# A streaming MoE block: a weight ring of 20 slots, four of them for down weights, and a gather from the unscaled residual rows

**Trace summary.** One profiled execution on the slowest core, in us unless ns is written; L12 is line 12 of the kernel. 1 busy time (PEld: TensorE's weight loads), 2 busy tenths in 40 slices (PEclk: granted clock), 3 DMA queues, 4 the chain that ended last, 5 costly groups with the idle time before them and its releaser, 6 DMA issues.

```text
span 1160.0 us, 13743 instructions
## 1 busy us (share of the span) xinstructions
PE 1069.3 (92%) x5650; PEld 533.2 (46%) x5650; DVE 264.7 (23%) x534; ACT 198.5 (17%) x382; POOL 68.1 (6%) x102
## 2 busy tenths in 40 slices
PE   8999993999999999999898989999999898989896
PEld 7988992743333333333333343333333333333332
DVE  5467453511111111111111131111111111111112
ACT  5455542401000000000000000000000000000002
POOL 2053036000000000000000000000000000000000
PEclk9999996999999999999999979999999999999999
DMA  9974460479999999999999999999999999999994
GB/s 325 386 297 145 157 234 20 164 303 429 428 427 428 429 428 429 428 428 429 429 429 428 428 427 429 427 427 429 427 430 428 429 428 427 431 427 430 428 427 198
DMA packets 43600, 437.25 MB, mean 377 GB/s; under 512 B 5296, under 2 KB 5296, under 8 KB 18992
## 3 DMA queue, kind: packets, MB, share of 16 engines
q1 hardware_dynamic: 42864, 434.71, 89.8%
q0 software_dynamic: 704, 2.10, 0.6%
HBM read 435.75 MB, written 1.05 MB: 377 GB/s over the span
## 4 chain that ended last, share of the span: by engine, by line
PE 59%; DMA 30%; DVE 5%; ACT 3%; POOL 2%; issue 1%; SPq 0%; DVEq 0%; ACTq 0%; POOLq 0%
DMA ring<-in_w_gate_up 28%; PE ps L1303 24%; PE ps L1321 13%; PE ps L1120 8%; PE ps L1288 4%; PE ps L1275 3%; PE ps L1112 3%; ACT act_T L752 1%; PE ps L1343 1%; POOL bias_rest L567 1%; DVE w_low L802 1%; DMA bias_rest<-in_b_gate_up 1%; ACT p_sb L715 1%; DMA g_mix_b<-in_g_mix 1%; PE ps L1309 1%
## 5 line engine op out<-in xcount | busy, mean ns | idle before, releaser
L1303 PE MATMUL ps<-ring,xsT 128*64 128x512 f32 x2048 | 459.1, 597 | 29.2 <-DMA ring<-in_w_gate_up 26.7
L1303 PEld LDWEIGHTS ps<-ring,xsT 128*64 128x64 f32 x2048 | 144.8, 137 | 311.4 <-issue 261.3
L1321 PE MATMUL ps<-ring,act_T 128*64 128x512 f32 x1024 | 226.8, 595 | 22.2 <-ACT act_T L752 22.2
L1321 PEld LDWEIGHTS ps<-ring,act_T 128*64 128x64 f32 x1024 | 71.3, 137 | 155.6 <-issue 134.8
L1008 DVE TENSOR_SCALAR glu<-ps 128x512 f32<-128x512 f32 x32 | 22.1, 692 | 452.2 <-PE ps L1303 452.2
L1120 PE MATMUL ps<-hT,w_high 128*128 128x256 f32 x576 | 108.5, 288 | 0.6 <-DVEq L847 0.4
L749 ACT ACTIVATE sig<-glu 128x512 f32<-128x512 f32 x32 | 20.2, 630 | 511.1 <-DVE glu L1008 511.1
L1017 DVE COPY ys<-ps 64x512 f32<-64x512 f32 x32 | 22.2, 694 | 312.1 <-PE ps L1321 312.1
L802 DVE TENSOR_TENSOR w_low<-ring,w_high 128x512 fp32r<-128x512 f32 x111 | 78.5, 718 | 64.2 <-ACT w_high L624 63.9
L1120 PEld LDWEIGHTS ps<-hT,w_high 128*128 128x128 f32 x576 | 89.3, 191 | 2.0 <-issue 0.9
L1120 PE MATMUL ps<-hT,w_low 128*128 128x256 f32 x288 | 81.4, 283 | 0.0
(11 more groups left out here) (234 smaller groups left out, 588.1 us busy)
## 6 DMA issues: line engine op xcount, KB each, us to landing
ring<-in_w_gate_up SPq DMA_DIRECT2D x128, 2048.0 KB, 29.8
ring<-in_w_down SPq DMA_DIRECT2D x64, 2048.0 KB, 33.2
ring<-in_w_in SPq DMA_DIRECT2D x20, 1024.0 KB, 14.4
ring<-in_w_out SPq DMA_DIRECT2D x4, 1024.0 KB, 5.4
ring<-in_w_conv_o SPq DMA_DIRECT2D x2, 1024.0 KB, 14.1
ring<-in_w_attn_o SPq DMA_DIRECT2D x2, 1024.0 KB, 14.4
x_res<-in_x SPq DMA_DIRECT2D x2, 512.0 KB, 3.7
out<-h_tok SPq DMA_DIRECT2D x4, 256.0 KB, 2.0
```

The source lines that it names most:

```text
L1303: ins = pe.matmul(bank[lo:lo + 64, :], xsT[parity][:, k, stationary], ring[:, u % NSLOT, 512 * g:512 * g + 512], start=(k == 0), stop=(k = ...
L1321: ins = pe.matmul(ps[7][64 * half:64 * half + 64, :], act_T[:, lo:lo + 64], w[:, 512 * half:512 * half + 512], start=(k == 0), stop=(k == ...
```

**Timings so far.**

| what | value |
|---|---|
| median of 3 runs | 1163.41 us (1163.0 to 1164.18) |
| profiled execution: its time | 1161.81 us |
| profiled execution: its span | 1160.0 us |
| TensorE busy | 1069.3 us, 92% of the span |
| VectorE, ScalarE, GpSimd busy | 264.7, 198.5, 68.1 us |
| moved by DMA | 437.25 MB, mean 377 GB/s |
| gate-up products (L1303), down products (L1321) | 459.1 us, 226.8 us busy |

**Reference program.**

```python
D_MODEL = 1024; SEQ = 256; N_EXPERTS = 32; TOP_K = 4; D_FF = 1024      # all float32, one batch
h = rmsnorm(x, g_mix)
cb, cc, cx, q, k, v, fl, gc, ga = split_cols(h @ w_in)
y_conv = short_gated_conv(cb, cc, cx, conv_w) @ w_conv_o
o = forgetting_attention(q, k, v, log_sigmoid(fl + b_f))
mixed = sigmoid(gc) * y_conv + sigmoid(ga) * (o @ w_attn_o)
x = x + mixed @ w_out
h2 = rmsnorm(x, g_ffn)                                 # (256, 1024)
# top 4 of 32 experts by h2 @ w_router + b_router, gates = softmax of the four logits; each expert:
gu = xb @ w_gate_up[e] + b_gate_up[e]                  # w_gate_up[e] is (1024, 2048), 8 MB
x_glu, x_lin = minimum(gu[:, :1024], 7), clip(gu[:, 1024:], -7, 7)
act = x_glu * sigmoid(1.702 * x_glu) * (x_lin + 1)
ys = act @ w_down[e] + b_down[e]                       # w_down[e] is (1024, 1024), 4 MB
x = x + sum over the four experts of gate * ys
out = rmsnorm(x, g_final)
```

**Change tried.** The 16 slots of the ring hold only gate-up weights once the mixer is done, two experts of 8 slots. Four more slots, for the down weights of one expert, lie in buffers of the mixer that are dead by then (`qk`, `v`, `cc`, `ga`, `att`, part of `u`); the tiles of the router and the experts that lay there move to `h`, `w`, `gc`. The load order becomes gate-up 0, gate-up 1, down 0, gate-up 2, down 1, and so on to gate-up 31, down 30, down 31. The tokens are no longer scaled before the gather: `x_res` is gathered, the reciprocal root is multiplied into `pick`, and `g_ffn` is multiplied in by ScalarE as it copies the gathered rows. GpSimd splits the bias before it waits for the conv projection, in `att` instead of `cc`.

```diff
-        for name, size in (("ring", NSLOT * 8), ("x", 8), ("h", 8), ("w", 8), ("hT", 16), ("qk", 8), ("v", 4),
-                           ("cc", 4), ("u", 5), ("gc", 8), ("ga", 8), ("bias", 4), ("att", 6)):
+        for name, size in (("ring", NSLOT * 8), ("qk", 8), ("v", 4), ("cc", 4), ("ga", 8), ("att", 6), ("u", 5),
+                           ("x", 8), ("h", 8), ("w", 8), ("hT", 16), ("gc", 8), ("bias", 4)):
...
-        ring = at("ring", "ring", 0, [P, NSLOT, SLOT])
+        ring = at("ring", "ring", 0, [P, NSLOT + DOWN_USES, SLOT])
...
-        bias_rest = at("bias_rest", "cc", 0, [3 * E, FF])
+        bias_rest = at("bias_rest", "att", 0, [3 * E, FF])
...
         @block.sync
...
+            def wait_for_gate_up(it, j, i):
+
+                if i < 3:
+                    sp.wait_ge(gu_freed, it * (TPB * GU_FREED) + (GU_FREED * j + GU_ROWS * (i + 1)))
                 else:
...
+                    sp.wait_ge(gu_ready, it * TPB + (j + 1))
+
+            def wait_for_down(it, j, q):
+
+                if q == 0:
+                    sp.wait_ge(down_freed, it * (TPB * DOWN_FREED) + (DOWN_FREED * j + 2))
+                else:
+                    sp.wait_ge(down_ready, it * TPB + (j + 1))
+
+            def follow(it, j, gate_up=True):
+
+                if gate_up:
+                    for i in range(4):
+                        wait_for_gate_up(it, j, i)
+                        load_gate_up(it * TPB + (j + 2), j, i)
+                for q in range(2):
+                    wait_for_down(it, j, q)
+                    load_down(it * TPB + (j + 1), q)
+
+            for j in range(2):
+                for i in range(4):
+                    s = gu_slot(j, GU_ROWS * i)
+                    sp.wait_ge(low_ready, max(chunks_done(mixer_uses(s + n)[-1]) for n in range(2)))
+                    load_gate_up(j, j, i)
+            sp.wait_ge(chunk_used, last_chunk(group("ya", 1)) + 1)
+            load_down(0, 0)
+            sp.wait_ge(merged_ready, 4)
+            sp.wait_ge(squares_summed, 2 * NT * 2)
+            sp.wait_ge(logits_ready, 1)
+            load_down(0, 1)
+            with sp.Fori(0, BODIES - 1) as it:
                 for j in range(TPB):
-                    stream_task(it * TPB + j, it, j)
+                    follow(it, j)
+            follow(BODIES - 1, 0)
+            follow(BODIES - 1, 1)
+            follow(BODIES - 1, 2, gate_up=False)
...
         @block.gpsimd
...
             pool.wait_ge(pv_done, PAIRS)
-            pool.dma_start(g_ffn_b[:, :], g_ffn.rearrange("(a n) -> a n", a=1).broadcast_to([P, D]))\
-                .then_inc(gffn_loaded, 16)
-            pool.wait_ge(chunk_used, last_chunk(group("yc", 1)) + 1)
-            pool.dma_start(w_rt[:, :, :], w_router.rearrange("(k p) n -> p k n", p=P)).then_inc(wrt_loaded, 16)
-            pool.dma_start(g_ffn_col[:, :], g_ffn_cols).then_inc(wrt_loaded, 16)
-
             for half in range(2):
                 for piece in range(3):
                     pool.dma_start(bias_rest[E * piece:E * piece + E, :], b_gate_up[:, FF * half:FF * half + FF])\
...
             pool.nop().then_inc(bias_ready, 1)
 
+            pool.wait_ge(chunk_used, last_chunk(group("yc", 1)) + 1)
+            pool.dma_start(w_rt[:, :, :], w_router.rearrange("(k p) n -> p k n", p=P)).then_inc(wrt_loaded, 16)
+            pool.dma_start(g_ffn_col[:, :], g_ffn_cols).then_inc(wrt_loaded, 16)
+            pool.dma_start(g_ffn_row[:, :, :], g_ffn.rearrange("(i p j) -> p i j", p=P, j=GU_ROWS)).then_inc(wrt_loaded, 16)
+
             for half in range(2):
...
-            pool.tensor_tensor(h_tok[:, NT - 1, :], h_tok[:, NT - 1, :], g_ffn_b[:, :], ALU.mult).then_inc(h2_by_pool, 1)
...
         @block.scalar
...
-            act.activation(h_tok[:, NT - 1, :], x_res[:, NT - 1, :], ACT.Copy, scale=rstd[:, 1, NT - 1:NT])\
-               .then_inc(h2_scaled, 1)
...
             def copy_gathered(pair, parity, half, bank=ps[6]):
 
                 act.wait_ge(gathered, pair * 2 + half + 1)
-                act.copy(xsT[parity][:, 4 * half:4 * half + 4, :],
-                         bank[:, :].rearrange("p (k n) -> p k n", k=4)).then_inc(xsT_ready, 1)
+                for k in range(4):
+                    i, j = divmod(4 * half + k, GU_ROWS)
+                    ins = act.activation(xsT[parity][:, 4 * half + k, :], bank[:, P * k:P * k + P], ACT.Copy,
+                                         scale=g_ffn_row[:, i, j:j + 1])
+                ins.then_inc(xsT_ready, 1)
...
         @block.vector
...
-            for t in range(NT - 1):
-                dve.scalar_tensor_tensor(out=h_tok[:, t, :], in0=x_res[:, t, :], scalar=rstd[:, 1, t:t + 1],
-                                         in1=g_ffn_b[:, :], op0=ALU.mult, op1=ALU.mult).then_inc(h2_by_vector, 1)
...
             def make_pick(pair):
 
-                for t, rank_b in enumerate(columns(pair, 0, 1)):
-                    ins = dve.tensor_tensor(pick[:, t, :].rearrange("p (b s) -> p b s", b=2), slots, rank_b, ALU.is_equal)
+                columns(pair, 0, 1)
+                for t in range(NT):
+                    for b in range(2):
+                        ins = dve.tensor_scalar(pick[:, t, CAP * b:CAP * b + CAP], slot_f[:, :], col_now[:, t, 0, b:b + 1],
+                                                rstd[:, 1, t:t + 1], ALU.is_equal, ALU.mult)
                 ins.then_inc(pick_ready, 1)
...
         @block.tensor
...
-                        rows = h_tok[:, t, :].rearrange("p (i c j) -> p i j c", c=P, j=gu_rows)[:, i, j, :]
+                        rows = x_res[:, t, :].rearrange("p (i c j) -> p i j c", c=P, j=GU_ROWS)[:, i, j, :]
...
             def down(it, j):
                 for k in range(KD):
...
+                    if k % DOWN_ROWS == 0:
+                        pe.wait_ge(down_loaded[k // DOWN_ROWS], it * (16 * TPB) + 16 * (j + 1))
                     lo = P * (k % 4) + 64 * (k // 4)
-                    w = in_slot(u, 2)[:, k % 2, :]
+                    w = ring[:, NSLOT + k // 2, :].rearrange("p (k n) -> p k n", k=2)[:, k % 2, :]
```

More of the change, by code:

```diff
@@ L55 @@
 MIXER_USES = 2 * W_IN_GROUPS + 2 + 2 + 4
[L56 to L59, removed]
+GU_USES, DOWN_USES = 8, 4
+GU_FREED, DOWN_FREED = GU_USES - 1, DOWN_USES - 1
+GU_ROWS, DOWN_ROWS = 2, 4
 MASKED = -1e30
@@ L166, in build @@
         square0 = at("square0", "ga", 0, [P, 512])
-        square1 = at("square1", "u", 0, [P, 512])
-        square2 = at("square2", "cc", 0, [P, 512])
+        square1 = at("square1", "att", 0, [P, 512])
+        square2 = at("square2", "w", 0, [P, 512])
         TILE = [slice(0, P), slice(P, 3 * P)]
@@ L176, in build @@
         neg_c = at("neg_c", "ga", 4096, [3 * 32, 3 * P], BF16)
[L177 to L186, removed]
+        w_rt = at("w_rt", "u", 0, [P, KD, E])
+        x2T = [at(f"x2T{i}", "gc", 4 * KB * i, [P, 4, SEQ]) for i in range(2)]
+        logits = at("logits", "gc", 0, [P, NT, E])
+        chosen = at("chosen", "gc", KB, [P, NT, E])
+        eq4 = at("eq4", "gc", 2 * KB, [P, NT * TOPK, E])
+        eg4 = at("eg4", "gc", 3 * KB, [P, NT * TOPK, E])
         xsT = [at(f"xsT{i}", "hT", 4 * KB * i, [P, KD, P]) for i in range(2)]
@@ L195, in build @@
         chosen_x = at("chosen_x", "hT", 14 * KB, [P, NT, E])
[L196 to L208, removed]
+        act_T = at("act_T", "h", 0, [P, 512])
+        ys = [at(f"ys{h}", "h", 2 * KB + 2 * KB * h, [P, 512]) for h in range(2)]
+        sig = at("sig", "h", 6 * KB, [P, 512])
+        glu = at("glu", "w", 0, [P, 512])
+        lin = at("lin", "w", 2 * KB, [P, 512])
+        routeT = at("routeT", "w", 2 * KB, [E, 2, SEQ])
+        xge = at("xge", "w", 0, [E, XCOLS])
+        xlt = at("xlt", "w", 256, [E, XCOLS])
+        xst = at("xst", "w", 512, [E, XCOLS])
+        past = at("past", "w", 768, [P, XCOLS])
+        swi = at("swi", "w", 4 * KB, [P, 512])
+        act_sb = at("act_sb", "w", 6 * KB, [P, 512])
+        back = [at(f"back{i}", "u", 2 * KB + KB * i, [P, SEQ]) for i in range(2)]
         bias_gu = at("bias_gu", "bias", 0, [3 * E, 2 * FF], BF16)
-        bias_rest = at("bias_rest", "cc", 0, [3 * E, FF])
-        bias_down = at("bias_down", "gc", 0, [E, D])
-        g_final_b = at("g_final_b", "gc", 4 * KB, [P, D])
+        bias_rest = at("bias_rest", "att", 0, [3 * E, FF])
+        bias_down = at("bias_down", "gc", 4 * KB, [E, D])
+        g_final_b = at("g_final_b", "gc", 0, [P, D])
         ident = sb("ident", [P, P])
@@ L232, in build @@
         g_ffn_col = sb("g_ffn_col", [P, KD])
+        g_ffn_row = sb("g_ffn_row", [P, KD // GU_ROWS, GU_ROWS])
         ss = sb("ss", [P, 3, NT, 2])
@@ L266, in build @@
         first_low_ready = sem("first_low_ready")
-        slot_freed = sem("slot_freed")
+        down_loaded = [sem(f"down_loaded{q}") for q in range(2)]
+        gu_freed = sem("gu_freed")
+        down_freed = sem("down_freed")
         plan_ready = sem("plan_ready")
@@ L278, in build @@
         pv_done = sem("pv_done")
-        gffn_loaded = sem("gffn_loaded")
```

(106 more changed lines are left out.)

**Predicted.** The weight stream was taken to bound the kernel from about 238 us on. First product to end: 3.7 + 882 + 2 + 40, 928 us against 926.3; so 1163.4 - 19 = 1145 us, range 1136 to 1156 us.

**Outcome.** The edit saved 1.6% of the run time.

| | before | after |
|---|---|---|
| median | 1163.77 us (4 runs, 1163.0 to 1164.18) | 1144.69 us (4 runs, 1144.1 to 1145.22) |
| ratio after to before | | 0.9837, 95% interval 0.982 to 0.9854 |
| profiled execution: its time, its span | 1161.81, 1160.0 us | 1144.46, 1142.7 us |
| TensorE busy | 1069.3 us, 92% | 1069.4 us, 94% |
| moved by DMA | 437.25 MB | 436.73 MB |

The work is the same; the kernel is 19.1 us shorter. The forecast was 1145 us. The page of the kernel after, its 40 slices (28.6 us each), answers the earlier trace rows: the plateau is as high as before and begins and ends earlier.

What follows compares the result with a forecast made beforehand.

Steps and rivals of the forecast that it cites:

- The anchor: Expert stage: the weight stream waits for released slots, so the first expert product, 233.72 us, sets its start; forecast near 212.5 us.
- The 20 us: Before the output projection: TensorE stands still 20.77 us for GpSimd's bias split; splitting earlier gives about 20 us back.
- One microsecond from the unscaled tokens: Before the first expert product: dropping the scaling of the tokens gives about 1 us more.
- Ring and order cancel: From first expert product to end: the ring itself about cancels, 928 us against 926.3 before.
- Four more slots filled before the start: Before the first expert product: 20 slots filled instead of 16, 4.2 MB or 9.8 us less to stream.
- The tail behind the down weights of the last expert but one: At the end: after down of expert 30 lands, TensorE still has 40 us of work.
- The holes: In the weight stream after the first expert product: 2 us allowed for a short hole.
- The way to slower: Four down slots: queue empty 0.8 us with every expert, 32 cost 26 us, time near 1171 us; chance of slower 0.06.

**Why the prediction was right, and which terms of it were off.**

**Main cause.** The gain of 19.1 us comes from one part of the change: GpSimd splits the gate-up bias before it waits for the conv projection. With that part alone in the kernel before, the time is 1141.83 us (ratio 0.9818, 0.9802 to 0.9835), at least the gain of the whole change (0.9837, 0.982 to 0.9854); with the whole change and only the split put back behind the wait, it is 1166.76 us, 0.28% slower than before. TensorE's longest wait for the input of the output projection is 20.8 us in both kernels that split late and 0.9 us in both that split early.

The early split is not free for VectorE: from 113 to 146 us its operations took 24.1 us beside the split and 15.8 us without it. TensorE was busy 33.00 of these 33 us either way.

**The anchor: right.** The prediction said that everything after the first expert product is paced by the weight stream, so that an earlier first product moves the end by as much. The first product came 22.0 us earlier (233.72 to 211.72 us; 212.5 was forecast). With the split alone moved it came 21.6 us earlier and the span shrank by 21.3 us, so the shift reached the end almost whole. The stream stood at 428 GB/s before and after. The Trainium skill, "DMA: Bandwidth & Descriptors", section "Where 436 GB/s comes from", gives 435 GB/s as the ceiling of the fabric into the on-chip memory. It also says that between HBM and that memory the HBM side, about 358 GB/s, is the limit. The trace, with one core streaming, shows 428 GB/s, 1.6% under the first figure and above the second; here the measurement decides.

**The 20 us: right, with a term that the forecast did not have.** TensorE's wait fell from 20.77 to 0.90 us, 19.9 us. Another 1.0 us is the clock: while TensorE stood still its granted clock was 0.50 (1.2 GHz), and the first 72 products of the output projection behind it took 17.95 us; in the kernel after, which kept 1.00 (2.4 GHz) there, they took 16.91 us without the wait. With the 1.1 us of the next paragraph these make the 22.0 us.

**One microsecond from the unscaled tokens: right in size for its stage, through another door.** The stage from the start of the output projection's last row additions to the first expert product fell from 14.9 to 13.8 us. It took 14.8 us with the split alone moved and 13.8 us with the split put back in the kernel after, so it goes with the gather; no run changed the gather alone. But the stretch in which VectorE scaled the tokens did not shrink: from the choice of the experts to the first gather it took 2.44 us before and 2.76 us after, since two sums of the residual stand in it instead of one and the `pick` operations grew from 0.49 to 0.98 us. What shrank is a tiny operation ahead of it, the negated maximum (128x2). VectorE and GpSimd in the kernel before, with the split early, and then in the kernel after:

```profile
201.91 2.34 POOL L592 TENSOR_TENSOR h_tok<-h_tok,g_ffn_b 128x1024 f32<-128x1024 f32 x1 [1.92 <-ACT h_tok L726]
...
202.63 1.64 DVE L940 TENSOR_SCALAR topn<-top 128x2 f32<-128x2 f32 x1
```

```profile
203.31 0.31 DVE L963 TENSOR_SCALAR topn<-top 128x2 f32<-128x2 f32 x1
```

It took 1.64 us (1.56 us in the kernel before) and ended at 204.27 us, within 0.02 us of the end of GpSimd's scaling (204.25 us); without that scaling it takes 0.31 us. The Trainium skill, "SBUF — State Buffer", section "Who interferes with whom", says that a `tensor_scalar` of VectorE, if its operands meet certain conditions, can use the port pair that it shares with GpSimd, and that the one which comes second then waits for the other's whole instruction. The trace agrees: the tiny operation began 0.7 us into the scaling and ended with it.

**Ring and order cancel: the mechanism right, the sum 3 us short.** Forecast were 928 us from the first product to the end, measured were 931.0 (926.3 before). The terms:

- Four more slots filled before the start: forecast 9.8 us. With the first expert's down weights loaded only after the first product, and all else as in the kernel after, the kernel took 8.2 us more, 1152.9 us; 1.4 us of the rest is the second hole named below, which that kernel does not have.
- The tail behind the down weights of the last expert but one: forecast 40 us, measured 40.8 us; before, 26.0 us stood behind the last gate-up load. With the order of before for the loads from expert 25 on, 26.0 us stand there again and 11.6 us vanish in all (919.4 us from the first product to the end, and a time of 1136.17 us). So it is the order, gate-up two experts ahead of down, that makes TensorE lag behind the stream at the end, and that eats what the ring gives.
- The holes, stretches in which the stream runs below its plateau: forecast 2 us; this is the mis-sized term. From the first release, when the first slots of the ring come free (215.53 us), to the landing of those down weights (1101.93 us) pass 886.4 us, where 377.5 MB at 428 GB/s take 882 us: 4.4 us. The stream ran at 233 GB/s from 215 to 220 us, of which 4.5 us follow the first release, and at 311 GB/s from 235 to 240 us. Against 428 GB/s that is 1.8 and 1.4 us, together 3.2 us; where the rest lies is not known. The second hole is the wait of the second expert's down load for the first down product.

The three parts of the expert stage add up: from the first product to the first release 3.6 us before and 3.8 us after, from there to the last landing that holds TensorE up 896.7 and 886.4 us, and the tail 26.0 and 40.8 us. 0.2 - 10.3 + 14.8 are the 4.7 us by which the stage grew.

**The way to slower: did not happen.** Had the queue run empty at each down load for 0.8 us, the stream would have stood at about 417 GB/s (12.58 MB in 30.2 us). It stood at 426 to 431 GB/s in every slice of the plateau. A down load still has 23.8 us between issue and landing in the median (33.2 us before), so it waits behind gate-up loads that were issued long ago.

That the time met the forecast within 0.3 us is partly luck. The first product came 0.8 us earlier than forecast, and the rest took 3.0 us more. The forecast's own terms, 21.2 us off before the experts and 1.7 us on behind them, take 1163.4 us to 1143.9 us; it rounded them to 19 us and the result, 1144.4, up to 1145. And the two spans differ by 17.3 us only, where the medians differ by 19.1 us.

**What to carry to other kernels.**

In a kernel whose long stage is paced by a stream that restarts when buffers come free, look at what holds back the first release; a helper engine's work, put one wait too late, cost 20 us there, and TensorE lost nothing when it was moved ahead of the wait. The deeper ring saved here only the bytes that it holds at the start, once (8.2 us), and an issue order that runs one operand two steps ahead took that back at the end, where the last step's work has no load left to hide behind (40.8 us instead of 26.0): measure from the last landing to the end. Here the best of both, the deep ring with the down weights issued first near the end, took 1136.17 us.

**What the runs showed of the hardware.**

- A long wait of TensorE costs more than the wait. In the 20.8 us in which it stood still, its granted clock fell to 0.50 (1.2 GHz), and the 72 products behind the wait took 17.95 us in the kernel before and 19.29 us in the kernel after with the split put back, against 16.91 us at 1.00 (2.4 GHz).
- TensorE's granted clock can fall while the engine is hardly ever idle. In the kernel with the changed order of the last loads it stood at 0.62, 0.50 and 0.85 in the three stretches of 5 us from 200 to 215 us, with 0.50 (1.2 GHz) from 202 to 211 us, in the router's products (128x32 and 128x512), with TensorE busy 4.95 to 5.00 us of every 5. Just before, from 198 to 200 us, TensorE was busy 1.25 us of 2.00. The kernel after, with the same instructions and the same 1.25 us there, kept 1.00. The first expert product came 3.5 us later for it, and in a stream-bound kernel that shift reaches the end.
- A VectorE operation on 128x2 numbers took 1.64 us beside a GpSimd multiplication over 128x1024 and 0.31 us without it, on the path that sets the start of the stream.
